# A hybrid SSM and attention trunk on eight cores: u leaves PSUM unscaled on ScalarE, and the inverse root is applied after the reordering

## The chip, the cores and the metric

The kernel runs on the 8 cores of one Trainium2 chip. The metric is the device time in microseconds of the slowest core. Each core computes the output for its own 128 of 1024 frames and repeats the work on everything that lies before them, so all cores run the same program on arrays of the same size.

## The reference

Two residual layers are applied to 16 learned meta tokens and 1024 frames of width 1024. The part that matters here is the input of the first (even) layer:

```
z = _rmsnorm(h, norm_g) @ w_in
q, k, v, g_sb, u, g_ssm = split(z)
y_sb  = stick_breaking(q, k, v) * silu(g_sb)
y     = gelu(s5_scan(u, ...))
y     = y * sigmoid(y @ w_glu + b_glu)
y_ssm = y * silu(g_ssm)
out   = concat(y_sb, y_ssm) @ w_out

_rmsnorm(x, g) = x * rsqrt(mean(x * x) + 1e-6) * g
```

`u` has 512 channels in 32 groups of 16. Each group drives a 64-dimensional complex state, `h_t = a h_(t-1) + B u_t`, over all positions. The inverse root `rsqrt(mean(x*x) + eps)` is one number for each position. The product with the weights is linear, so the number may be applied to z after the product.

## The kernel before, in words

The program has blocks one after another: the input stage (`input_stage`), the keys together with the stick-breaking attention (`key_stage`, `attention_stage`), and the odd layer. The change lies in the input stage, which takes the span's first 127 us.

**Weights.** A tile is 128 output columns with all 1024 inputs, 512 KB. Each tile passes three hands. SyncE loads it into one of two stages (`send_tiles`, L189), and its load waits until the remainder of the tile two places before has been taken. ScalarE rounds it to a high part, `w_hi` (`round_tile`, L204 to L209), into one of three slots, for which the product that last used the slot must be over. VectorE then takes the remainder, `w_lo` (`rest_tile`, L212 to L216). TensorE makes a product of a tile in 24 matmuls (`tile_product`, L230): high by high, high by low, low by high for 8 pieces of the contraction. The tiles of this stage come in the order u0 to u3, gs0 to gs3 (the gate of the SSM half), gb0 to gb3 (the gate of the attention half), v0, v1.

**The order of the work** is written out by hand for each engine. A list `order` (L415 to L420) gives TensorE's order and each product's PSUM bank in a ring of eight. A bank is free when the engine named for it has emptied it.

- TensorE: u in 12 products of 352 positions, keyed (tile, third), with three small groups `ms` between them; gs0 to gs3 with 208 positions each; gb0 to gb3, each followed by two groups of transposes `w1`; 16 products `v` (the state's input from the reordered u); 4 products `z`.
- `ms` (L622 to L629): a matrix of -1 times a diagonal of inverse roots lays a block's inverse roots, one per position, along the free dimension on all partitions. ScalarE copies them into `rinv` (`keep_factor`, L533). The roots come from ScalarE's sums of squares (`square_row`, `take_roots`), and VectorE inverts them and builds the diagonals (`invert`, L710).
- VectorE: `keep_u` (L740) multiplies each u product in PSUM by `rinv` and writes it to `uT`, with the 8 places of a group of eight positions apart (position 8c+j goes to row j, column c). The last third of a tile takes three instructions. The tensor operations of this stage share the helper line L680.
- ScalarE stores each finished `uT` tile to DRAM (L584), and GpSimd loads it back reordered as `uj` (`move_u`, L492 to L498): 16 partitions for each of the 8 places, 32 groups by 132 columns. Tiles u0 to u2 are moved together in 8 transfers, then u3 in 8.
- VectorE also computes, in between, the state's input matrix, `turn_inputs` (L854) in three calls with 2, 3 and 2 places, after which `ba_ready` lets TensorE transpose (`w1`); then it scales each gate by `rinv` (`scale_gate`, L762), takes remainders, and computes the output matrix (`turn_outputs`, L858). At the end it builds `bbd` (L884 to L889) and counts up `bb_kept`.
- ScalarE evicts the `v` products (L599), and before the first of them it waits for `bb_kept`, since `v` overwrites the matrix that `bbd` is copied from. The `z` products are evicted behind them (L608, L609). VectorE makes one last addition, and the block ends.

Of the kernel before, what the change touches and what calls it, by code (L numbers as in the profile page):

```python
# [21 lines left out]
ALU = mybir.AluOpType  # L22
# [340 lines left out]
def input_stage(nc, m, a, area):  # L363
# [14 lines left out]
    def block_rows(t):  # L378
# [15 lines left out]
    dcol = area.take("d_col", G)  # L394
    ar, ai = aneg, m.p["ai"]
# [7 lines left out]
    ones_set = m.sem("ones_set")  # L403
# [4 lines left out]
    u_moved, dt_ready, c_copied, ba_ready, ca_ready, uq_done, w3_moved, b_used = (  # L408
        m.sem(x) for x in ("u_moved", "dt_ready", "c_copied", "ba_ready", "ca_ready", "uq_done",
# [11 lines left out]
    for key in order:  # L421
        plan.add(key, {"ms": "roots", "u": "dve", "gs": "dve", "gb": "dve"}.get(key[0], "act"))
# [7 lines left out]
    u_parts, z_parts, bb_kept = m.sem("u_parts"), m.sem("z_parts"), m.sem("bb_kept")  # L430

    with nc.Block() as block:  # L432
        @block.sync
        def _(sp):
# [35 lines left out]
            sp.wait_ge(u_moved, 16 * 2 * TC)  # L470

        @block.gpsimd
        def _(pool):
# [18 lines left out]
            def move_u(t0, t1):  # L492

                for t in range(t0, t1):
                    pool.wait_ge(u_saved[t], 16)
                for j in range(TC):
                    pool.dma_start(m.uj[GC * j:GC * j + GC, 8 * t0:8 * t1, :],
                                 u_dram[t0:t1].rearrange("t (g c) j s -> j c (t g) s", c=GC)[j]).then_inc(u_moved, 16)  # L498
# [9 lines left out]
        def _(act):  # L508
# [24 lines left out]
            def keep_factor(j):  # L533
# [4 lines left out]
                               scale=-1.0).then_inc(ring.emptied["roots"], 1)  # L538
# [13 lines left out]
            x_high(5)  # L552
            keep_factor(0)
# [20 lines left out]
            for key in act_order:  # L574
# [3 lines left out]
                if key[0] == "u":  # L578
                    _, t, c = key
                    if t == NU and c == 0:  # L580
                        round_tile(m, act, TILE["gs2"])
                    if c == NCHUNK - 1:
                        ring.wait_emptied(act, n)
                        act.dma_start(u_dram[t], uT[t % NU]).then_inc(u_saved[t], 16)  # L584
                elif key[0] in ("gs", "gb"):
                    g, i = (4, key[1]) if key[0] == "gs" else (0, key[1])
                    if TILE["gs0"] + 3 + (i if g else i + 4) <= TILE["v1"]:
                        round_tile(m, act, TILE["gs0"] + 3 + (i if g else i + 4))
# [23 lines left out]
        def _(pe):  # L612
# [7 lines left out]
            for key in order:  # L620
                n = index[key]
                if key[0] == "ms":  # L622
                    ring.wait_free(pe, n)
                    for t in range(3 * key[1], 3 * key[1] + 3):
                        pe.wait_ge(laid, t + 1)
                        w, o = block_rows(t), P * (t % 3)
                        last = nc.tensor.matmul(ring.bank(n)[:, o:o + w], m.ones[0:w], diagonal[t % 3][0:w, 0:w], start=True,
                                                stop=True, skip_group_check=True)
# [47 lines left out]
        def _(dve):  # L676
# [63 lines left out]
            def keep_u(t, c):  # L740
                n = index["u", t, c]
                if c == 0 and t >= NU:
                    dve.wait_ge(u_saved[t - NU], 16)
                ring.wait_emptied(dve, index["ms", c])
                ring.wait_filled(dve, n)
                z = ring.bank(n)[:, 0:CHUNK].rearrange("p (c j) -> p c j", j=TC)
                w = m.rinv[:, CHUNK * c:CHUNK * (c + 1)].rearrange("p (c j) -> p c j", j=TC)
                s0 = META // TC + CHUNK * c // TC
                out = uT[t % NU].rearrange("p j c -> p c j")
                if c < NCHUNK - 1:  # L750
                    tt(out[:, s0:s0 + CHUNK // TC], z, w, ALU.mult).then_inc(ring.emptied["dve"], 1)
                else:

                    n0 = (CHUNK - 2 * META) // TC
                    mc = META // TC
                    tt(out[:, s0:s0 + n0], z[:, 0:n0], w[:, 0:n0], ALU.mult).then_inc(u_parts, 1)
                    tt(out[:, NSEQ:NCH], z[:, n0:n0 + mc], w[:, n0:n0 + mc], ALU.mult).then_inc(u_parts, 1)
                    dve.wait_ge(u_parts, 2 * (t + 1))
                    tt(out[:, 0:mc], z[:, n0 + mc:n0 + 2 * mc], w[:, n0 + mc:n0 + 2 * mc],
                       ALU.mult).then_inc(ring.emptied["dve"], 1)  # L760

            def scale_gate(key):  # L762
                n = index[key]
                ring.wait_filled(dve, n)
# [37 lines left out]
            keep_u(0, 0)  # L802
            keep_u(1, 0)
# [71 lines left out]
            for i, key in enumerate(gates):  # L875
# [6 lines left out]
                if i % 2:  # L882
                    turn_outputs(i, 2)
# [1384 lines left out]
```

## Time and profile before

| | |
|---|---|
| median of 3 runs | 461.61 us (461.33 to 462.28) |
| the profiled execution | 459.39 us |
| its span, slowest core (core 7) | 457.6 us (cores: 450.1 to 457.6) |
| TensorE busy | 387.6 us, 85% |
| VectorE busy | 345.2 us, 75% |
| ScalarE busy | 211.1 us, 46% |
| GpSimd busy | 70.0 us, 15% |
| granted TensorE clock, core 7 | 0.944 of full speed |

The profile is of one execution; its own time is 459.39 us, of which 1.8 us lie around core 7's span. Busy shares are means over stages that have different limits. Times below are from the start of the span of the core named.

### The profile page before, as it was taken

To read this page: it belongs to the slowest core of one execution; us is meant where nothing else is said; L and a number is where in the kernel's file an instruction comes from. 1 tells how busy PE (TensorE), PEld (TensorE's weight loads), DVE (VectorE), ACT (ScalarE), POOL (GpSimd) and SP (SyncE) were. 2 spreads that over 40 slices of the span, in tenths; PEclk is the share of its full clock that TensorE was granted. 3 is DMA by queue.
4 is the path that set the end of the run, shared out by engine and by line. 5 is a ranking of instruction groups with operands and counts; after the bars stand their busy time and mean duration, and the time that the engine had idled before them with its cause. 6 is when DMAs were issued, how large, how long until landed. Compare 5 with 4: busy or idle time off the path is not lost. (4 is left out here: it accounts for less than half of the span.)

```text
span 457.6 us, 7657 instructions; the slowest of 8 cores (450.1 to 457.6 us)
## 1 busy us (share of the span) xinstructions
PE 387.6 (85%) x3003; PEld 350.9 (77%) x3003; DVE 345.2 (75%) x709; ACT 211.1 (46%) x379; POOL 70.0 (15%) x73
## 2 busy tenths in 40 slices
PE   0899994985889998998899959899977978799677
PEld 0899994975889998997876936566876878699367
DVE  7776989599299998658760596999655999867790
ACT  5755412244622202534541536778354455737820
POOL 1000022200330400355620210322000210000000
PEclk9999997897999999999999979999989599979979
DMA  7995459940055110022100050100039457932021
GB/s 200 328 333 178 153 155 192 198 144 1 1 74 123 47 46 2 28 69 90 46 1 1 0 185 0 47 1 3 1 81 293 149 157 238 280 121 94 0 92 47
DMA packets 16852, 48.06 MB, mean 105 GB/s; under 512 B 5504, under 2 KB 6016, under 8 KB 16672
## 3 DMA queue, kind: packets, MB, share of 16 engines
q1 hardware_dynamic: 15472, 43.24, 31.9%
q0 software_dynamic: 768, 2.16, 3.1%
q10 hardware_dynamic: 576, 2.16, 1.4%
q8 instruction: 24, 0.39, 0.3%
q14 instruction: 12, 0.10, 0.1%
HBM read 43.69 MB, written 2.69 MB: 101 GB/s over the span
## 5 line engine op out<-in xcount | busy, mean ns | idle before, releaser
L230 PE MATMUL wide<-x_hi,w_hi_a 128*128 128x352 f32 (+1 forms) x216 | 69.0, 319 | 19.7 <-DVE w_lo_a L216 19.7
L230 PE MATMUL wide<-x_lo,w_hi_a 128*128 128x352 f32 (+1 forms) x216 | 68.0, 315 | 0.0
L230 PE MATMUL wide<-x_hi,w_lo_a 128*128 128x352 f32 (+1 forms) x216 | 68.0, 315 | 0.0
L230 PEld LDWEIGHTS wide<-x_hi,w_hi_a 128*128 128x128 f32 x216 | 42.9, 198 | 20.1 <-issue 13.1
L209 ACT ACTIVATE w_hi_a<-w_raw_a 128x1024 fp32r<-128x1024 f32 x32 | 33.4, 1051 | 31.7 <-PE bank L230 14.3
L1214 DVE RECIPROCAL squares<-squares 128x352 f32<-128x352 f32 (+1 forms) x16 | 34.0, 2123 | 14.6 <-ACT squares L1107 14.6
L230 PEld LDWEIGHTS wide<-x_lo,w_hi_a 128*128 128x128 f32 x216 | 42.9, 199 | 0.0
L230 PEld LDWEIGHTS wide<-x_hi,w_lo_a 128*128 128x128 f32 x216 | 42.8, 198 | 0.0
L216 POOL TENSOR_TENSOR w_lo_a<-w_raw_a,w_hi_a 128x1024 fp32r<-128x1024 f32 x13 | 32.7, 2520 | 61.8 <-ACT w_hi_a L209 61.7
L1018 PE MATMUL wide<-w_hi_a,x_hi 128*128 128x256 f32 (+1 forms) x104 | 29.3, 282 | 4.3 <-PEq L432 2.5
L216 DVE TENSOR_TENSOR w_lo_a<-w_raw_a,w_hi_a 128x1024 fp32r<-128x1024 f32 x19 | 23.6, 1243 | 9.6 <-ACT w_hi_a L209 9.6
L1018 PE MATMUL wide<-w_lo_a,x_hi 128*128 128x256 f32 (+1 forms) x104 | 29.3, 282 | 0.0
L1018 PE MATMUL wide<-w_hi_a,x_lo 128*128 128x256 f32 (+1 forms) x104 | 29.1, 280 | 0.0
L1507 DVE TENSOR_TENSOR_SCAN stick<-stick,zero 128x896 f32<-128x896 f32 (+2 forms) x12 | 25.7, 2142 | 1.2 <-ACT stick L1442 1.2
L995 POOL TENSOR_TENSOR squares_lo<-squares,squares_hi 128x352 fp32r<-128x352 f32 (+1 forms) x16 | 14.2, 887 | 74.3 <-ACT squares_hi L1098 72.7
L1331 PE MATMUL wide<-k_or_s,ca 128*128 128x512 f32 (+2 forms) x48 | 24.1, 627 | 0.8 <-ACT squares L1107 0.8
L216 DVE TENSOR_TENSOR w_lo_b<-w_raw_b,w_hi_b 128x1024 fp32r<-128x1024 f32 x16 | 20.3, 1298 | 5.3 <-ACT w_hi_b L209 5.3
L230 PE MATMUL bank<-x_hi,w_hi_a 128*128 128x352 f32 (+1 forms) x72 | 22.3, 310 | 0.7 <-DVE w_lo_a L216 0.7
L1018 PEld LDWEIGHTS wide<-w_hi_a,x_hi 128*128 128x128 f32 (+1 forms) x104 | 18.9, 182 | 4.8 <-issue 2.7
L230 PE MATMUL bank<-x_hi,w_lo_a 128*128 128x352 f32 (+1 forms) x72 | 22.0, 306 | 0.0
L230 PE MATMUL bank<-x_lo,w_hi_a 128*128 128x352 f32 (+1 forms) x72 | 22.0, 306 | 0.0
L1123 DVE TENSOR_TENSOR k_or_s<-k_or_s,s_rows 128x848 f32<-128x848 f32 (+6 forms) x28 | 20.5, 733 | 1.0
(375 smaller groups left out, 1066.7 us busy)
## 6 DMA issues: line engine op xcount, KB each, us to landing
w_raw_a<-w_even SPq DMA_DIRECT2D x24, 512.0 KB, 4.3
w_raw_b<-w_odd SPq DMA_DIRECT2D x12, 512.0 KB, 5.5
ca<-x_rows SPq DMA_DIRECT2D x8, 512.0 KB, 10.4
w_raw_a<-w_odd SPq DMA_DIRECT2D x6, 512.0 KB, 5.2
w_raw_b<-wo_odd SPq DMA_DIRECT2D x5, 512.0 KB, 4.3
x_ring<-x_cols SPq DMA_DIRECT2D x3, 704.0 KB, 9.7
k_or_s<-x_cols SPq DMA_DIRECT2D x3, 704.0 KB, 13.8
w_raw_a<-wo_even SPq DMA_DIRECT2D x4, 512.0 KB, 7.8
```

The source lines that it names most:

```text
L209: act.activation(m.split[m.split_of[i]][0], m.stage[m.stage_of[i]], ACT.Copy).then_inc(m.w_hi, 1)
L216: eng.tensor_tensor(lo, m.stage[m.stage_of[i]], hi.bitcast(F32), ALU.subtract).then_inc(lo_done(m, i)[0], 1)
L230: ins = nc.tensor.matmul(out, w[:, k], x[:, k, cols], start=(k == 0 and n == 0), stop=(k == KD - 1 and n == 2))
L995: pool.tensor_tensor(squares_lo[:, 0:w], squares[u % 2][:, 0:w], squares_hi[u % 2][:, 0:w].bitcast(F32), ALU.subtract).then_inc(sq_split, 1)
L1018: last = nc.tensor.matmul(out, x[:, k, cols], w[:, 0:2, k, :], start=(k == 0 and j == 0), stop=(k == KD - 1 and j == 2))
L1123: return dve.tensor_tensor(o, x, y, op)
L1214: dve.reciprocal(r, r).then_inc(inverted, 1)
L1331: nc.tensor.matmul(z[:, c], qd[:, i, :], m.kT[:, i // 3, c], start=True, stop=True, skip_group_check=True)
L1507: return dve.tensor_tensor_scan(back, back, zero.broadcast_to((P, n)), first, ALU.mult, ALU.add)
```

## The change

ScalarE now takes over `keep_u`. It copies each u product from PSUM to `uT` as it is, with no factor, and stores the tile itself behind the last third. The inverse root is applied after the reordering instead: `scale_u` on VectorE multiplies `uj` in place by `rinv_j`, in two parts, for tiles u0 to u2 (128 x 3168 elements) and for u3 (128 x 1056). On a partition of `uj` the factor depends on the place of eight, so it needs a layout of its own: `invert` builds a second matrix for each block of 128 positions (`picked`), and `ms` gets a second, short matmul for each block, whose result ScalarE copies into `rinv_j`. The semaphore for the reordered u is split in two, one for each move. The rounding of gs2 and gs3 on ScalarE now both stand behind the last u store, and VectorE takes the remainders of gs2 and gs3 ahead of the last `turn_inputs`. The call of `turn_inputs` with 3 places goes ahead of them.

```diff
+    picked = [m.vc0[:, GG + P * i:GG + P * (i + 1)].rearrange("p (j c) -> p j c", j=TC) for i in range(3)]
+    rinv_j = m.vc0[:, 3 * GG:3 * GG + NCH]
...
-        plan.add(key, {"ms": "roots", "u": "dve", "gs": "dve", "gb": "dve"}.get(key[0], "act"))
+        plan.add(key, {"ms": "roots", "u": "u", "gs": "dve", "gb": "dve"}.get(key[0], "act"))
...
+                act.activation(rinv_j[:, o + c * j:o + c * j + k], ring.bank(n)[:, 3 * P:3 * P + k], ACT.Copy).then_inc(
+                    ring.emptied["roots"] if j < 2 else factors, 1)
...
+            def keep_u(t, c):
+                n = index["u", t, c]
+                if c == 0 and t >= NU:
+                    act.wait_ge(u_saved[t - NU], 16)
+                ring.wait_filled(act, n)
...
+                if c < NCHUNK - 1:
+                    act.activation(out[:, s0:s0 + CHUNK // TC], z, ACT.Copy).then_inc(ring.emptied["u"], 1)
+                else:
...
+                    act.wait_ge(u_kept, 2 * (t + 1))
+                    ring.wait_emptied(act, n)
+                    act.dma_start(u_dram[t], uT[t % NU]).then_inc(u_saved[t], 16)
...
                     for t in range(3 * key[1], 3 * key[1] + 3):
-                        pe.wait_ge(laid, t + 1)
+                        pe.wait_ge(laid, 2 * (t + 1))
...
+                        last = nc.tensor.matmul(ring.bank(n)[:, o:o + w8], picked[t % 3][0:w].rearrange("p j c -> p (j c)"),
+                                                eights[0:w, 0:w8], start=True, stop=True, skip_group_check=True)
...
-                    if g2 == 0:
-                        pe.wait_ge(u_moved, 16 * 2 * TC)
+                    if g2 in (0, 4 * NU):
+                        pe.wait_ge(u_scaled, 1 if g2 == 0 else 2)
...
+                    dve.tensor_scalar(picked[t % 3][0:w], bc(of_eight[0:w], 2, GC), m.rrow[0:w, t:t + 1], None,
+                                      ALU.mult).then_inc(laid, 1)
...
-            keep_u(0, 2)
-            keep_u(1, 2)
             rest_tile(m, dve, TILE["gs1"])
-            keep_u(2, 2)
             turn_inputs(0, 2)
-            keep_u(3, 0)
-            keep_u(3, 1)
+            turn_inputs(2, 3)
             rest_tile(m, dve, TILE["gs2"])
-            keep_u(3, 2)
-            turn_inputs(2, 3)
+            rest_tile(m, dve, TILE["gs3"])
             turn_inputs(5, 2)
             dve.nop().then_inc(ba_ready, 1)
+
+            def scale_u(part, lo, hi):
+                dve.wait_ge(u_moved[part], 16 * TC)
+                dve.wait_ge(factors, 4)
+                ring.wait_emptied(dve, index["ms", 2])
+                tt(m.uj[:, lo:hi], m.uj[:, lo:hi], bc(rinv_j, 1, hi - lo), ALU.mult).then_inc(u_scaled, 1)
...
-                rest = TILE["gs0"] + 3 + i
+                rest = TILE["gs0"] + 4 + i
...
                 if i % 2:
                     turn_outputs(i, 2)
+                if i == 3:
+                    scale_u(0, 0, 8 * NU)
+                elif i == 5:
+                    scale_u(1, 8 * NU, G)
...
-            dve.wait_ge(u_moved, 16 * 2 * TC)
+            dve.wait_ge(u_scaled, 2)
             dve.tensor_copy(m.uq, m.uj[:, :, NCH - NYC:NCH]).then_inc(uq_done, 1)
```

Three places where instructions moved. The first is VectorE behind the remainder of gs1, before the change. `s_rows` with `inverse_root` is u's multiplication, `w_lo_a` a remainder, `k_or_s` and `x_ring` with `a_powers` are `turn_inputs`, `mix` is a gate.

```order
L680 TENSOR_TENSOR s_rows<-wide,inverse_root 128x44x8 x2
L216 TENSOR_TENSOR w_lo_a<-w_raw_a,w_hi_a 128x1024
L680 TENSOR_TENSOR s_rows<-bank,inverse_root 128x40x8
L680 TENSOR_TENSOR s_rows<-bank,inverse_root 128x2x8 x2
L680 TENSOR_TENSOR k_or_s<-k_or_s,a_powers 128x16x48
```

The same place in the change: the 3-place call has passed ahead, and two remainders stand together.

```order
L724 TENSOR_TENSOR k_or_s<-k_or_s,x_ring 128x16x48 x2
L216 TENSOR_TENSOR w_lo_a<-w_raw_a,w_hi_a 128x1024 x2
L724 TENSOR_TENSOR k_or_s<-k_or_s,a_powers 128x16x32
L724 TENSOR_TENSOR x_ring<-k_or_s,a_powers 128x512
L724 TENSOR_TENSOR k_or_s<-k_or_s,a_powers 128x16x32
```

The second is VectorE between the gates, in the change (`ca` is `turn_outputs`, `v_or_u` the reordered u). Before, no row wrote `v_or_u` here.

```order
L724 TENSOR_TENSOR ca<-ca,s_query 128x16x32
L724 TENSOR_TENSOR v_or_u<-v_or_u,s_query 128x3168
L724 TENSOR_TENSOR mix<-wide,inverse_root 128x208
L216 TENSOR_TENSOR w_lo_a<-w_raw_a,w_hi_a 128x1024
L724 TENSOR_TENSOR mix<-bank,inverse_root 128x208
```

The multiplication of 3168 elements stands ahead of the gate of gb0, and that of 1056 ahead of the gate of gb2.

The third is ScalarE at the last u products, in the change. Before, only a rounding stood ahead of the store, and one behind it.

```order
L561 ACTIVATE s_rows<-wide 128x44x8 x2
L564 ACTIVATE s_rows<-bank 128x40x8
L565 ACTIVATE s_rows<-bank 128x2x8
L566 ACTIVATE s_rows<-bank 128x2x8
L569 DMA u_reorder<-s_rows 128x1056
L209 ACTIVATE w_hi_a<-w_raw_a 128x1024 x3
```

The roundings of gs2, gs3 and gb0 now follow on the copies of u and the store.

## Rows read from the trace of the kernel before

**Rows 1.** Waits in the span's first 130 us, summed: us, times, longest

```profile
ACT w_hi_a L209 <- DMA w_raw_a<-w_even: 12.4, 4, 7.4
DVE w_lo_a L216 <- ACT w_hi_a L209: 9.6, 5, 3.5
```

**Rows 2.** Timeline of VectorE, core 7: start, us, what, [idle before <-releaser]

```profile
74.92 1.29 DVE L680 TENSOR_TENSOR k_or_s<-k_or_s,x_ring 128x512 f32<-128x512 f32 x2
...
87.04 1.23 DVE L216 TENSOR_TENSOR w_lo_a<-w_raw_a,w_hi_a 128x1024 fp32r<-128x1024 f32 x1 [3.54 <-ACT w_hi_a L209]
...
90.52 1.23 DVE L216 TENSOR_TENSOR w_lo_a<-w_raw_a,w_hi_a 128x1024 fp32r<-128x1024 f32 x1 [1.97 <-ACT w_hi_a L209]
...
98.26 1.23 DVE L216 TENSOR_TENSOR w_lo_a<-w_raw_a,w_hi_a 128x1024 fp32r<-128x1024 f32 x1 [0.95 <-ACT w_hi_a L209]
...
111.27 0.59 DVE L889 COPY uT<-k_or_s 64x256 f32<-64x256 f32 x2
```

**Rows 3.** Timeline of ScalarE, core 7, end of the stage

```profile
111.89 0.39 ACT L599 ACTIVATE k_or_s<-bank 128x264 f32<-128x264 f32 x1 [5.63 <-DVE uT L889]
...
125.27 0.59 ACT L609 ACTIVATE v_or_u<-wide 16x512 f32<-16x512 f32 x1
```

**Rows 4.** Timeline of VectorE, core 4: end of bbd, start of the next block

```profile
110.47 0.59 DVE L889 COPY uT<-k_or_s 64x256 f32<-64x256 f32 x2
127.50 1.99 DVE L1123 TENSOR_TENSOR s_rows<-k_or_s,a_powers 128x848 f32<-128x848 f32 x2 [0.31 <-PEq L432]
```

**Rows 5.** Timeline of VectorE, core 7: u's multiplications, the diagonals, turn_inputs

```profile
39.00 0.68 DVE L720 TENSOR_SCALAR ca<-ident,inverse_root_rows 128x128 f32<-128x128 f32 x3
...
44.71 1.45 DVE L680 TENSOR_TENSOR s_rows<-wide,inverse_root 128x352 f32<-128x352 f32 x2
...
66.94 0.95 DVE L680 TENSOR_TENSOR k_or_s<-k_or_s,a_powers 128x768 f32<-128x768 f32 x1
...
72.39 0.69 DVE L680 TENSOR_TENSOR k_or_s<-k_or_s,a_powers 128x512 f32<-128x512 f32 x1
```

**Rows 6.** Timeline of TensorE, core 7: an ms group, gs0, gs1, gs3

```profile
33.87 0.83 PE L627 MATMUL wide<-ca,ones 128*128 128x128 f32 x6
...
63.62 0.26 PE L230 MATMUL bank<-x_hi,w_hi_a 128*128 128x208 f32 x1
...
66.28 0.28 PE L230 MATMUL wide<-x_hi,w_hi_a 128*128 128x208 f32 x1
...
77.92 0.54 PE L230 MATMUL wide<-x_hi,w_hi_a 128*128 128x208 f32 x1 [6.12 <-DVE w_lo_a L216]
```

**Rows 7.** Timeline of ScalarE, core 7: a factor's copy, a store, the rounding of gs2

```profile
34.74 0.49 ACT L537 ACTIVATE inverse_root<-wide 128x384 f32<-128x384 f32 x1 [2.06 <-PE wide L627]
...
57.60 0.33 ACTq L584 DMA_DIRECT2D u_reorder<-uT  x1
63.82 1.06 ACT L209 ACTIVATE w_hi_a<-w_raw_a 128x1024 fp32r<-128x1024 f32 x1 [10.62 <-PE bank L230]
```

**Rows 8.** Timeline of GpSimd, core 7: the first move of u

```profile
65.29 4.85 POOL L497 DMA_DIRECT2D v_or_u<-u_reorder  x8 [62.53 <-DMA u_reorder<-uT]
```

**Rows 9.** DMA issues at 66 to 67, 77.5 to 78.6, 79.2 to 80, 88 to 88.9: us to landing

```profile
w_raw_a<-w_even SPq DMA_DIRECT2D x1, 512.0 KB, 5.9
...
w_raw_a<-w_even SPq DMA_DIRECT2D x1, 512.0 KB, 8.0
...
w_raw_a<-w_even SPq DMA_DIRECT2D x1, 512.0 KB, 10.0
...
w_raw_a<-w_even SPq DMA_DIRECT2D x1, 512.0 KB, 4.4
```

**Rows 10.** DMA queues from 75 to 85 us: packets, MB, share of 16 engines

```profile
q0 software_dynamic: 304, 0.91, 67.6%
q1 hardware_dynamic: 165, 0.61, 29.5%
```

**Rows 11.** Windows, core 7: us, PE, PEld, DVE, ACT, POOL busy, PEclk, DMA share, GB/s

```profile
75.00:85.00 10.00, 7.08 (x35) 7.08 (x35) 8.29 (x13) 1.70 (x3) 4.17 (x8) 0.52 1.04 170
```

More of the change, by code:

```diff
@@ L402, in input_stage @@
     consts, zi_sem, steps = (m.sem(x) for x in ("consts", "zeroed", "steps"))
-    ones_set = m.sem("ones_set")
+    u_moved = [m.sem("u_moved") for _ in range(2)]
+    ones_set, factors = m.sem("ones_set"), m.sem("factors")
     x_row_loaded = [m.sem("x_row_loaded") for _ in range(NROW)]
@@ L407, in input_stage @@
     u_saved = [m.sem("u_saved") for _ in range(4)]
-    u_moved, dt_ready, c_copied, ba_ready, ca_ready, uq_done, w3_moved, b_used = (
-        m.sem(x) for x in ("u_moved", "dt_ready", "c_copied", "ba_ready", "ca_ready", "uq_done",
+    dt_ready, c_copied, ba_ready, ca_ready, uq_done, w3_moved, b_used = (
+        m.sem(x) for x in ("dt_ready", "c_copied", "ba_ready", "ca_ready", "uq_done",
                            "w3_moved", "b_used"))
@@ L429, in input_stage @@
     last_tile = TILE["v1"]
-    u_parts, z_parts, bb_kept = m.sem("u_parts"), m.sem("z_parts"), m.sem("bb_kept")
+    z_parts, bb_kept, u_scaled, u_kept = m.sem("z_parts"), m.sem("bb_kept"), m.sem("u_scaled"), m.sem("u_kept")
     with nc.Block() as block:
@@ L469, in _ @@
             send_tiles(m, sp, last_tile + 2)
-            sp.wait_ge(u_moved, 16 * 2 * TC)
+            for part in u_moved:
+                sp.wait_ge(part, 16 * TC)
         @block.gpsimd
@@ L552, in _ @@
             x_high(5)
+            keep_u(0, 0)
+            keep_u(1, 0)
+            keep_u(0, 1)
             keep_factor(0)
@@ L557, in _ @@
             take_roots(1)
+            keep_u(1, 1)
+            keep_u(2, 0)
+            keep_u(2, 1)
             round_tile(m, act, TILE["u3"])
@@ L560, in _ @@
             square_row(6)
+            keep_u(0, 2)
             round_tile(m, act, TILE["gs0"])
@@ L579, in _ @@
                     _, t, c = key
-                    if t == NU and c == 0:
+                    if t < NU:
+                        continue
+                    keep_u(t, c)
+                    if c == NCHUNK - 1:
                         round_tile(m, act, TILE["gs2"])
-                    if c == NCHUNK - 1:
-                        ring.wait_emptied(act, n)
-                        act.dma_start(u_dram[t], uT[t % NU]).then_inc(u_saved[t], 16)
+                        round_tile(m, act, TILE["gs3"])
                 elif key[0] in ("gs", "gb"):
                     g, i = (4, key[1]) if key[0] == "gs" else (0, key[1])
-                    if TILE["gs0"] + 3 + (i if g else i + 4) <= TILE["v1"]:
-                        round_tile(m, act, TILE["gs0"] + 3 + (i if g else i + 4))
+                    if TILE["gs0"] + 4 + (i if g else i + 4) <= TILE["v1"]:
+                        round_tile(m, act, TILE["gs0"] + 4 + (i if g else i + 4))
                     ring.wait_emptied(act, n)
@@ L624, in _ @@
                     for t in range(3 * key[1], 3 * key[1] + 3):
-                        pe.wait_ge(laid, t + 1)
+                        pe.wait_ge(laid, 2 * (t + 1))
                         w, o = block_rows(t), P * (t % 3)
-                        last = nc.tensor.matmul(ring.bank(n)[:, o:o + w], m.ones[0:w], diagonal[t % 3][0:w, 0:w], start=True,
-                                                stop=True, skip_group_check=True)
+                        nc.tensor.matmul(ring.bank(n)[:, o:o + w], m.ones[0:w], diagonal[t % 3][0:w, 0:w], start=True,
+                                         stop=True, skip_group_check=True)
+                        o, w8 = 3 * P + P // TC * (t % 3), w // TC
+                        last = nc.tensor.matmul(ring.bank(n)[:, o:o + w8], picked[t % 3][0:w].rearrange("p j c -> p (j c)"),
+                                                eights[0:w, 0:w8], start=True, stop=True, skip_group_check=True)
                     last.then_inc(ring.filled, 1)
```

50 lines of the change are left out of this document (22 added, 28 removed).

## The prediction

> **What bounds the kernel now.** I read the summed waits first, then the timelines of VectorE, ScalarE and TensorE up to 130 us, then the DMA view of the weight loads. The waits show a loop [rows 1]: VectorE waits 9.6 us for ScalarE's rounding, ScalarE waits 12.4 us for tiles to load. A load is issued when VectorE has taken the remainder of the tile two places before, so a late remainder delays the load after next.
>
> VectorE's timeline shows what ends the stage. `ba_ready` comes at 74.92 + 1.29 = 76.2 us, and `bb_kept` at 111.27 + 0.59 = 111.86 us [rows 2]. ScalarE, idle for 5.63 us, starts its first v eviction at 111.89, and its last z eviction is over at 125.27 + 0.59 = 125.86 [rows 3]. The next block starts right behind. So **the stage ends some 15 us after `bb_kept`**, and `bb_kept` is the end of VectorE's own in-order list. TensorE is busy for 85% of the span, but here it isn't what ends last: it stands for 6.12 us before gs3 [rows 6] without the stage's end depending on it. A microsecond on VectorE's list ahead of `bb_kept` is one of the kernel's, since no later block waits for a point in time, only for this one.
>
> Of the 35.65 us from 76.2 to 111.86, VectorE waits 3.54 + 1.97 + 0.95 = 6.46 us for roundings [rows 2] and is at work for 29.2.
>
> **The change, part by part.** There are two stretches, up to `ba_ready` and from it to `bb_kept`, and a tail.
>
> *Up to `ba_ready`.* VectorE loses twelve evictions, eight at 1.45 / 2 = 0.73 us [rows 5] and four of three pieces, some 9 us. It gains nine small multiplications of the size of the diagonals, three for 0.68 us [rows 5], 2.0 us in all, and two small reductions. That looks like a gain of 6 us. But VectorE will spend most of it waiting, because before the last `turn_inputs` stand the remainders of gs2 and gs3, and these follow from TensorE and ScalarE:
>
> - TensorE's u products end at 63.62 [rows 6]. Each of three ms groups gets three more matmuls. The present ones, six rows a group, are busy for 0.83 us [rows 6]; the new ones write 16 columns in place of 128. The bounds are 0.2 and 0.8 us a group; I take 0.5, nearer to the same row count. That is 1.5 us. The last group also waits for six laid matrices in place of three, and for a root behind two sets of ScalarE's u copies: 0.4 us (bounds 0 and 1). Last u product: 65.5 us.
> - ScalarE copies the last third in three pieces. Its own copy of 384 columns takes 0.49 us [rows 7]; VectorE's write into places apart took 0.73 for 352 [rows 5]. With two short pieces the bounds are 0.6 and 1.0; I take 0.7. The store's issue is 0.33 [rows 7]. The rounding of gs2, 1.06 us, began at 63.82 right behind u3 [rows 7] and now ends at about 67.6. Its remainder takes 1.23 us [rows 2], to 68.9.
> - gs3 is rounded when gs0's product is over, 66.28 - 63.62 = 2.66 us [rows 6] behind 65.5, so at 68.2; rounded by 69.3, remainder over at 70.6.
> - The last `turn_inputs` took from 72.39 [rows 5] to 76.2, 3.8 us. `ba_ready` comes at **74.4, 1.8 us earlier**.
>
> *From `ba_ready` to `bb_kept`.* Work: 29.2 us, less gs3's remainder, which has moved ahead (1.2), plus `scale_u`. No row has 3168 elements. A tensor operation of 512 elements takes 0.69 us and one of 768 0.95 [rows 5], 1.02 ns for each further element, so 3168 take 0.95 + 2.4 = 3.4 us and 1056 take 1.2, together 4.6 us. Both stand in VectorE's list ahead of `bb_kept`, so they are paid in full: 29.2 - 1.2 + 4.6 = 32.6 us. Behind the first of them wait the gate of gb0, ScalarE's `silu` of it and the first `w1` evictions, and TensorE for those banks. `bb_kept` needs only gb3's gate of these.
>
> Waits: the load of gb0 is issued when gs2's remainder is over, at 68.9, and gb1's at 70.6. Now u0 and u1 are stored earlier, as ScalarE stores each as soon as it is copied. The move of u0 to u2, first issued at 65.29 [rows 8], begins when u2's store has landed; that is 2 to 5 us earlier, at 60 to 63. It isn't waited for in either kernel. But it will be in full swing when gb0 and gb1 are requested, with u3's store beside it. Before, gb0's load met the start of the move and landed in 5.9 us; the next two, requested 1.4 us apart in full swing, took 8.0 and 10.0; the one behind the moves took 4.4 [rows 9]. I take the pair for the new pair:
>
> - gb0 lands at 68.9 + 8.0 = 76.9 and is rounded at 78.0. VectorE is there at 74.8, so it waits 3.2 us.
> - gb1 lands at 70.6 + 10.0 = 80.6 and is rounded at 81.7. VectorE is there at 78.0 + 1.2 + 0.3 = 79.5 and waits 2.2 us.
> - gb2 and gb3 are requested at 79.2 and 82.9. They are needed at 87.0 (gb1's remainder from 81.7, `turn_outputs` for two places like the 3.8 us of `turn_inputs`, a gate) and at 88.5, so gb3, behind gb2 on one queue, costs about 1.0 us (bounds 0 and 2).
> - v1 waits for ScalarE as before, 0.95 us [rows 2].
>
> Together 7.4 us against 6.46. So `bb_kept` comes at 74.4 + 32.6 + 7.4 = 114.4 us against 111.86, **2.5 us later**.
>
> What the two queues did from 75 to 85 us is shown by their shares: q0, the move, had 67.6% of the engines' time, and q1, the tiles, 29.5% [rows 10]. The Trainium skill (DMA: Bandwidth & Descriptors, Queues, rings and completion order) has each DMA engine take turns between the queues that have work, a packet at a time; the trace agrees in that the tiles, on a queue of their own, are slowed by the move. By the page's rule, with the move, u3's store and the tiles as three queues, a tile's 2.5 us of engine time (0.52 MB at the row's 2.95 us for 0.61 MB) at a third of the turns is an estimate of some 9 us for gb0, and of 1 us more in the sum.
>
> *The tail.* From `bb_kept` to the next block's first row it is 15.1 us on core 7 (111.86 to 126.95) and 127.50 - 111.06 = 16.4 on core 4 [rows 4], with the same work. In the change, TensorE stands between gb2 and gb3 and again before the v products, so I expect the slower kind: +0.7 us (bounds -0.3 and +1.5).
>
> **Sum:** +2.5 + 0.7 = +3.2 us. The profiled execution's 459.39 us becomes 462.6. It stands 2.2 us under the median of 461.61, and against that the forecast is **464.8 us**.
>
> **The rivals.**
>
> *The loads are hidden (faster).* The one mechanism on the other side: the stores and the move start earlier, so the crowd on the DMA queues has thinned by 69 us, and gb0 and gb1 land in 4.4 us, as the load behind the moves did [rows 9]. gb0 would be rounded at 74.4, just when VectorE gets there, and gb1 at 76.1. Then only v1's 0.95 us of waits are left, and `bb_kept` comes at 74.4 + 32.6 + 1.0 = 108.0, 3.9 us earlier; with the tail, -3.2 us and 458.4 us. It decides from a landing of under 6 us for gb0 and 7 for gb1. For it speaks that three stores and a tile no longer go out within 3 us at 55 to 58. Against it: the move of 1.6 MB takes until far behind 75 us, and u3's store is as late as before. Chance 0.15.
>
> *No change that can be told.* The landings come halfway, or two of the sizes (ms groups, copies) are at their low bounds: `bb_kept` within 1 us of the old time, about 461.6. A measurement of this kernel tells 0.2% (0.9 us) from no change. Chance 0.10.
>
> *A slow TensorE behind the scaling (worse).* `scale_u` ahead of gb0's gate holds a bank and w1's evictions until some 99 us (gb3's remainder to 90.7, `turn_outputs` 3.8, scaling 3.4, the gate). gb3's product then starts at 99 to 101 after a long stand, and the clock may be at its 1.2 GHz level, as it was for most of 75 to 85 us, behind the stand before gs3 (granted 0.52) [rows 11]. Its gate, the v products and the z products shift, and the tail grows to 18 us while `bb_kept` comes at 115 or later: +6 us, 467.6. Against it: the products that lie between have slack of their own until 114. Chance 0.15.
>
> That ScalarE doesn't relieve VectorE at all is ruled out by the order of instructions: the twelve evictions are gone from VectorE's list.
>
> **How the numbers follow.** The forecast, slower by about 3 us with its own range of +1 to +5.5, has 0.60. Slower in all: 0.60 + 0.15 = 0.75, within 0.2%: 0.10, faster: 0.15. The range goes from 460.8, which leaves out most of the hidden loads, to 468.2, above the slow TensorE. It leaves out some 0.2. Its low end takes in u products and copies at their low bounds.
>
> **What would show it.** VectorE's rows `v_or_u<-v_or_u,s_query` at 3.4 and 1.2 us, between the gates. The last u product at about 65.5, `ba_ready` near 74.4. Waits of VectorE for `w_hi_a` of about 3 and 2 us behind the gates of gs0 and gs1, with loads of 8 and 10 us. The copy into `uT` over at about 114.4, and the next block at about 130. TensorE without the stand before gs3, but with one between gb2 and gb3. I am wrong if `bb_kept` comes before 112: then the loads were not slowed, or the wait moved to where I counted none. I am wrong in size if ScalarE's strided copies take far over 0.7 us, or the second `ms` matmuls cost more than 0.8 us a group.

## The result and the profile after

| | before | the change |
|---|---|---|
| median | 461.47 us (459.71 to 462.28, 4 runs) | 468.41 us (465.18 to 479.66, 4 runs) |
| the profiled execution | 459.39 us | 468.26 us |
| its core spans | 450.1 to 457.6, mean 454.5 | 455.6 to 466.5, mean 460.7 |

The ratio is 1.0132, with a 95% interval of 1.007 to 1.0195: slower by some 6 us. In some runs, as in that of 479.66 us, one die was granted a lower clock; they count in the medians but not in the ratios, of which there is none where too few other runs are left, and core spans are compared only on dies whose four cores were all granted at least 0.925 of TensorE's clock.

The summed waits of the first 130 us, core 1 (the slowest), are the counterpart of [rows 1]. Both ends of the loop have grown, VectorE's wait by 5.2 us and ScalarE's by 6.5:

```profile
ACT w_hi_a L209 <- DMA w_raw_a<-w_even: 18.9, 5, 10.2
DVE w_lo_a L216 <- ACT w_hi_a L209: 14.8, 8, 5.7
```

VectorE's timeline on the same core, answering to [rows 2, 4]: first the remainders of gs2 and gs3, then the end of the last `turn_inputs`, the later remainders with their waits, the two multiplications of the reordered u, the copy that ends `bb_kept`, and the next block.

```profile
69.62 2.50 DVE L216 TENSOR_TENSOR w_lo_a<-w_raw_a,w_hi_a 128x1024 fp32r<-128x1024 f32 x2 [2.52 <-ACT w_hi_a L209]
...
74.56 1.29 DVE L724 TENSOR_TENSOR k_or_s<-k_or_s,x_ring 128x512 f32<-128x512 f32 x2
...
82.18 1.23 DVE L216 TENSOR_TENSOR w_lo_a<-w_raw_a,w_hi_a 128x1024 fp32r<-128x1024 f32 x1 [5.74 <-ACT w_hi_a L209]
...
84.81 1.23 DVE L216 TENSOR_TENSOR w_lo_a<-w_raw_a,w_hi_a 128x1024 fp32r<-128x1024 f32 x1 [1.13 <-ACT w_hi_a L209]
...
91.57 1.23 DVE L216 TENSOR_TENSOR w_lo_a<-w_raw_a,w_hi_a 128x1024 fp32r<-128x1024 f32 x1 [1.39 <-ACT w_hi_a L209]
...
98.57 3.46 DVE L724 TENSOR_TENSOR v_or_u<-v_or_u,s_query 128x3168 f32<-128x3168 f32 x1
...
109.67 1.26 DVE L724 TENSOR_TENSOR v_or_u<-v_or_u,s_query 128x1056 f32<-128x1056 f32 x1
...
117.71 0.59 DVE L918 COPY uT<-k_or_s 64x256 f32<-64x256 f32 x2
...
134.47 1.99 DVE L1152 TENSOR_TENSOR s_rows<-k_or_s,a_powers 128x848 f32<-128x848 f32 x2 [0.31 <-PEq L436]
```

`ba_ready` comes at 74.56 + 1.29 = 75.85 us, `bb_kept` at 117.71 + 0.59 = 118.30, the next block at 134.47. The multiplications take 4.7 us, and gb0's remainder, the one at 82.18, is waited for by itself for 5.74 us. ScalarE shows why: it stands for 10.23 us until gb0's tile has landed.

```profile
59.54 0.82 ACT L561 ACTIVATE s_rows<-wide 128x352 f32<-128x352 f32 x1 [1.67 <-PE wide L230]
...
67.14 0.75 ACT L564 ACTIVATE s_rows<-bank 128x320 f32<-128x320 f32 x1 [2.98 <-PE bank L230]
...
67.70 0.24 ACT L566 ACTIVATE s_rows<-bank 128x16 f32<-128x16 f32 x1
68.03 0.33 ACTq L569 DMA_DIRECT2D u_reorder<-s_rows  x1
68.45 1.06 ACT L209 ACTIVATE w_hi_a<-w_raw_a 128x1024 fp32r<-128x1024 f32 x1 [0.51 <-ACT s_rows L566]
...
81.09 1.06 ACT L209 ACTIVATE w_hi_a<-w_raw_a 128x1024 fp32r<-128x1024 f32 x1 [10.23 <-DMA w_raw_a<-w_even]
```

The DMA view of the issues from 68 to 71 us (KB, us to landing) has gb0's load and u3's store beside it. The load is the slower for it: [rows 9] had 5.9 us for gb0's load and 8.0 for gb1's. The store is not, it took 11.4 us on core 7 before.

```profile
u_reorder<-s_rows ACTq DMA_DIRECT2D x1, 528.0 KB, 12.2
w_raw_a<-w_even SPq DMA_DIRECT2D x1, 512.0 KB, 10.1
```

GpSimd issued the move 3.6 us earlier than in [rows 8], while gb0's load was requested later, at 70.9 us and not between 66 and 67 [rows 9]. So the load meets the move in full swing and no longer its start (e3 tests this):

```profile
61.66 4.84 POOL L502 DMA_DIRECT2D v_or_u<-u_reorder  x8 [58.90 <-DMA u_reorder<-uT]
```

TensorE no longer stands before gs3 as in [rows 6], but for 5.66 us before gb0, for 5.50 behind the long multiplication, and for 4.09 before the last v products:

```profile
83.46 0.54 PE L230 MATMUL wide<-x_hi,w_hi_a 128*128 128x208 f32 x1 [5.66 <-DVE w_lo_a L216]
102.45 1.09 PE L657 MATMUL wide<-ident,k_or_s 128*128 128x128 f32 x4 [5.50 <-DVE mix L724]
...
118.87 1.16 PE L703 MATMUL bank<-v_or_u,x_ring 128*64 128x132 f32 x8 [4.09 <-ACT k_or_s L640]
```

The last of these was there before as well, with 3.61 us on core 7.

**All kernels in one table.** Each term is the mean over 8 cores of the profiled execution (e9: cores 0 to 5), in us from the span's start, taken from VectorE's timeline. "Waits" are VectorE's idle times over 0.3 us between `ba_ready` and `bb_kept`, "work" is the rest between them, "tail" goes from `bb_kept` to the next block. "Spans" is the mean core span minus that of the kernel before on the same chip, over all executions (standard error 0.1 to 0.3 us on either side, 0.6 for e10); for the change it is its profiled execution against that of before.

| kernel | `ba_ready` | waits | work | `bb_kept` | tail | next block | spans |
|---|---|---|---|---|---|---|---|
| before | 76.8 | 4.7 | 29.2 | 110.7 | 15.8 | 126.5 | 0 |
| the change | 75.5 | 9.0 | 32.8 | 117.3 | 15.8 | 133.1 | +6.1 |
| e1, again | 75.6 | 8.5 | 32.7 | 116.9 | 15.5 | 132.4 | +5.3 |
| e2, no scaling | 75.3 | 8.6 | 28.7 | 112.6 | 15.3 | 127.9 | +1.8 |
| e3, move held | 75.8 | 12.9 | 32.6 | 121.3 | 15.6 | 136.9 | +10.2 |
| e4, move cut | 75.2 | 4.0 | 32.7 | 111.9 | 15.7 | 127.6 | +1.2 |
| e5, scaling on GpSimd | 75.2 | 8.0 | 37.7 | 120.9 | 15.8 | 136.7 | +11.0 |
| e6, e5 with the cut move | 77.6 | 1.4 | 34.9 | 113.9 | 16.1 | 130.0 | +4.5 |
| e7, before, gs3 earlier | 77.8 | 8.2 | 28.0 | 114.0 | 15.9 | 130.0 | +4.0 |
| e8, no second `ms` | 73.0 | 9.4 | 32.7 | 115.1 | 15.3 | 130.4 | +5.6 |
| e9, before, move cut | 77.2 | 2.7 | 29.3 | 109.2 | 15.6 | 124.8 | -1.7 |
| e10, cut but late | 75.5 | 6.1 | 32.7 | 114.3 | 15.6 | 129.9 | +3.4 |
| e11, e7 with the cut move | 78.1 | 2.2 | 28.1 | 108.4 | 15.7 | 124.1 | -1.9 |
| e12, e9 again | 76.7 | 2.9 | 29.2 | 108.8 | 15.3 | 124.1 | -1.5 |

Between before and the change the terms are -1.3 + 4.3 + 3.6 + 0 = +6.6 us at the next block, and the spans say +5.3 to +6.1. Next block and spans agree within 1.0 us for every kernel but e8, where the block says +3.9 and the spans +5.6; the terms are of one execution each, and no finer split than that is safe.

### The profile page after: what moved, and what is told of

Same layout as the page of the kernel before. It is cut to its first block and busy times, and to the rows that moved or that the text cites. A ratio compares the mean times of both kernels' runs of the same rounds, so it can differ in the third digit from the quotient of the medians.

```text
span 466.5 us, 7714 instructions; the slowest of 8 cores (455.6 to 466.5 us)
## 1 busy us (share of the span) xinstructions
PE 394.8 (85%) x3021; PEld 358.9 (77%) x3021; DVE 343.6 (74%) x702; ACT 219.9 (47%) x403; POOL 69.9 (15%) x73
## 5 line engine op out<-in xcount | busy, mean ns | idle before, releaser
L230 PE MATMUL wide<-x_hi,w_hi_a 128*128 128x352 f32 (+1 forms) x216 | 70.9, 328 | 19.6 <-DVE w_lo_a L216 19.6
L230 PE MATMUL wide<-x_lo,w_hi_a 128*128 128x352 f32 (+1 forms) x216 | 70.0, 324 | 0.0
L230 PE MATMUL wide<-x_hi,w_lo_a 128*128 128x352 f32 (+1 forms) x216 | 69.8, 323 | 0.0
L230 PEld LDWEIGHTS wide<-x_hi,w_hi_a 128*128 128x128 f32 x216 | 44.7, 207 | 19.9 <-issue 14.1
L230 PEld LDWEIGHTS wide<-x_lo,w_hi_a 128*128 128x128 f32 x216 | 44.9, 208 | 0.0
L230 PEld LDWEIGHTS wide<-x_hi,w_lo_a 128*128 128x128 f32 x216 | 44.8, 207 | 0.0
L216 POOL TENSOR_TENSOR w_lo_a<-w_raw_a,w_hi_a 128x1024 fp32r<-128x1024 f32 x13 | 32.7, 2525 | 62.4 <-ACT w_hi_a L209 62.4
L1024 POOL TENSOR_TENSOR squares_lo<-squares,squares_hi 128x352 fp32r<-128x352 f32 (+1 forms) x16 | 14.1, 879 | 76.9 <-ACT squares_hi L1127 75.3
L1125 ACT ACTIVATE squares<-k_or_s 128x352 f32<-128x352 f32 x12 | 5.9, 492 | 30.8 <-DVE k_or_s L1152 30.0
```

The source lines that it names most:

```text
L216: eng.tensor_tensor(lo, m.stage[m.stage_of[i]], hi.bitcast(F32), ALU.subtract).then_inc(lo_done(m, i)[0], 1)
L230: ins = nc.tensor.matmul(out, w[:, k], x[:, k, cols], start=(k == 0 and n == 0), stop=(k == KD - 1 and n == 2))
L1024: pool.tensor_tensor(squares_lo[:, 0:w], squares[u % 2][:, 0:w], squares_hi[u % 2][:, 0:w].bitcast(F32), ALU.subtract).then_inc(sq_split, 1)
L1125: act.activation(squares[u % 2][:, 0:w], dst, ACT.Square).then_inc(squared, 1)
```

## The experiments

**e1: the change once more.** No edit.

> The changed kernel again, as the ground for the three beside it. Expected: 1.010 to 1.016 of the kernel before (some 466 to 469 us), bb_kept at 115.7 to 119 us over the cores, VectorE's wait for gb0's rounding 4.7 to 6.1 us.

Measured: 472.34 us median of 4 (467.49 to 475.71), no ratio; the spans say +5.3 us. The terms up to `bb_kept` are those of the first profile within half a microsecond and the next block comes 0.7 us earlier, so one profile of this kernel can carry the argument.

**e2: without the two multiplications.** u stays unscaled.

```diff
-                tt(m.uj[:, lo:hi], m.uj[:, lo:hi], bc(rinv_j, 1, hi - lo), ALU.mult).then_inc(u_scaled, 1)
+                dve.nop().then_inc(u_scaled, 1)
```

> The changed kernel without the two multiplications of the reordered u (u stays unscaled; the waits and everything else stay). Theory A (the stage ends by VectorE's list, and both multiplications are paid in full): bb_kept 4.6 us earlier than in the changed kernel, on every core, and the whole 4 to 5 us faster than it, near 1.003 of the kernel before. Theory B (the copies on ScalarE and the longer ms groups hold TensorE, which ends the stage): bb_kept may move, but the next block starts less than 1.5 us earlier. Theory C (the loads set VectorE's list, and waits fill what work is taken away): less than 2 us.

Measured: ratio 1.0004 (0.9953 to 1.0055), `bb_kept` 4.3 us earlier than in e1, spans 3.5 us shorter. The work falls by 4.0 us, the waits stay at 8.6. So of their 4.7 us some 4 are paid at `bb_kept` and 3.5 in the spans, a little less than the 4 to 5 us expected, and they make up over half of the loss. The waits have nothing to do with them.

**e3: the first move held back until gb1's tile has landed.**

```diff
+            wait_tile_loaded(m, pool, TILE["gb1"])
             move_u(0, NU)
```

> The changed kernel with the first move of u held by GpSimd until the tile gb1 has landed. Theory A (the earlier move is what slows the loads of gb0 and gb1): gb0 lands in 4 to 6 us instead of 10, the wait of 4.7 to 6.1 us for it falls under 1.5, gb2 and gb3 get some of the slowness instead (up to 3 us), bb_kept 2 to 5 us earlier. Theory B (loads of these tiles are slow at this point whatever the move does, for all cores read at once): landings stay at 8 to 10 us and nothing changes.

Measured: ratio 1.0251 (1.015 to 1.0353). The wait for gb0 was 0.65 to 1.1 us, so the move was what had slowed its load. But no time was won: `bb_kept` came 4.4 us later than in e1, as the later waits grew to 7.4 to 12.6 us. On core 7 the remainder before the long multiplication, gb3's, now has the long wait, and the load issued between 80 and 90 us took 13.9 us, with q0, the moves, at 73.4% of the engines' time (DMA view, 80 to 90 us):

```profile
97.55 1.23 DVE L216 TENSOR_TENSOR w_lo_a<-w_raw_a,w_hi_a 128x1024 fp32r<-128x1024 f32 x1 [9.77 <-ACT w_hi_a L209]
```

```profile
q0 software_dynamic: 279, 0.91, 73.4%
...
w_raw_a<-w_even SPq DMA_DIRECT2D x1, 512.0 KB, 13.9
```

The part of the expectation that held the collision to be a matter of gb0 and gb1 alone fell: in the change and here alike, a tile loaded beside the uncut move pays.

**e4: the change, with the first move cut in three.** Each tile of u is moved as soon as it is stored: 32 transfers of 66 KB in place of 8 of 198 KB and 8 of 66.

```diff
-            move_u(0, NU)
+            for t in range(NU):
+                move_u(t, t + 1)
...
-                dve.wait_ge(u_moved[part], 16 * TC)
+                dve.wait_ge(u_moved[part], 16 * TC * (1 if part else NU))
```

> The changed kernel with the first move cut in three, each part of eight transfers sent as soon as its tile of u is stored (from about 52 us instead of 61). Theory A (collision in time): two thirds of the move are over by 66 us, gb0 lands in 6 to 8 us instead of 10, bb_kept 2 to 4 us earlier. Theory B (the move's rate is bound by something that does not let it finish sooner, and its tail lies on the loads all the same): gb0's landing stays at 9 to 10 us, bb_kept within 1 us of the changed kernel.

Measured: ratio 1.0018 (0.995 to 1.0086), waits 4.0 us in place of 8.5, `bb_kept` 5.0 us earlier, spans 4.1 us shorter. It is the largest recovery of any edit. gb0's load landed in 3.3 to 5.2 us on the eight cores, where the change had 9.1 to 10.5, and gb1's in 4.9 to 8.6. This is gb0's on core 0 (DMA view, 68 to 71 us):

```profile
w_raw_a<-w_even SPq DMA_DIRECT2D x1, 512.0 KB, 3.6
```

GpSimd starts 9.7 us earlier on core 0 than the change on core 1:

```profile
51.98 4.31 POOL L502 DMA_DIRECT2D v_or_u<-u_reorder  x8 [49.23 <-DMA u_reorder<-s_rows]
58.65 8.33 POOL L502 DMA_DIRECT2D v_or_u<-u_reorder  x16 [2.35 <-DMA u_reorder<-s_rows]
```

Two things changed at once here, the start and the form of the transfers. e10 parts them.

**e5: both multiplications on GpSimd, behind the second move.**

```diff
+                pool.wait_ge(u_moved[part], 16 * TC)
+                pool.tensor_tensor(m.uj[:, lo:hi], m.uj[:, lo:hi], bc(rinv_j, 1, hi - lo), ALU.mult).then_inc(u_scaled, 1)
```

> The changed kernel with both multiplications on GpSimd, the move in one piece as in the change. Theory A: as e2_noscale, bb_kept at 111 to 114 us, within 0.3% of the kernel before. Theory B (GpSimd's multiplication slows VectorE's tensor operations beside it): VectorE's rows between the gates are longer than 0.69 us for 512 elements, and bb_kept is over 114.

Measured: ratio 1.0227 (1.0125 to 1.0329), and by the spans, +11.0 us, the slowest of all. VectorE was freed of 4.7 us and lost 9.5. GpSimd's and VectorE's timelines of core 7:

```profile
84.71 9.28 POOL L513 TENSOR_TENSOR v_or_u<-v_or_u,s_query 128x3168 f32<-128x3168 f32 x2
```

```profile
84.39 10.69 DVE L216 TENSOR_TENSOR w_lo_a<-w_raw_a,w_hi_a 128x1024 fp32r<-128x1024 f32 x1 [1.13 <-ACT w_hi_a L209]
```

A remainder that takes 1.23 us everywhere else took 10.69: it began at 84.39, GpSimd at 84.71 ran until 93.99, and the remainder ended at 95.08. It is the same on all eight cores: the remainder takes 10.52 to 10.99 us, and each time it had begun before GpSimd did. The Trainium skill (SBUF — State Buffer, Who interferes with whom) states that a VectorE instruction with two SBUF inputs contends with a GpSimd instruction that reads SBUF; both are of this kind here, and the trace agrees.

**e6: e5 with the cut move of e4.**

> The changed kernel with the first move cut in three as in e4_split, and both multiplications of the reordered u done by GpSimd instead of VectorE. Without the multiplications (e2_noscale) bb_kept came about 4 us earlier, and with the cut move about 5 us. Theory A (the two add up, since the one is work in VectorE's list and the other waits in it): bb_kept at 107 to 108.5 us, some 3 us ahead of the kernel before, time 0.992 to 0.996 of it. GpSimd's remainders take 2.5 us for 1024 elements here, so 3168 should take about 7.8 us and 1056 about 2.6, over before 100 us. Theory B (GpSimd's work or the v products behind it become the end): bb_kept at 108 but the tail over 17 us, no gain.

Measured: ratio 1.0113 (0.9976 to 1.0249), spans +4.5 us, against +1.2 for e4. The waits are down to 1.4 us, yet the work is 34.9, and on cores 4 and 5 the stall falls ahead of `ba_ready` (84.5 and 85.7 us). The two gains don't add up, because the stall of some 9 us eats the slack that the faster loads gave.

**e7: the kernel before, with gs3 rounded behind u3's store and its remainder taken ahead of the last `turn_inputs`.** Nothing else of the change.

```diff
+                        if t == NU:
+                            round_tile(m, act, TILE["gs3"])
...
             turn_inputs(2, 3)
+            rest_tile(m, dve, TILE["gs3"])
             turn_inputs(5, 2)
...
-                rest = TILE["gs0"] + 3 + i
+                rest = TILE["gs0"] + 4 + i
```

> The kernel before with the reordering alone: gs3 is rounded right behind u3's store and its remainder taken ahead of the last turn_inputs, everything else as before (u's multiplications stay on VectorE, ahead of the move). Theory A (VectorE's list and the loads): ba_ready 1.2 us later, gb1's load is requested some 4 us earlier but meets the move more fully, so bb_kept within 1.5 us of the kernel before, and the stand of TensorE of 6.1 us before gs3 is gone without any gain from that. Theory B (that stand costs time): 2 us or more faster.

Measured: ratio 1.0067 (1.0025 to 1.0109), spans +4.0 us. `bb_kept` came 3.3 us later than before, more than the 1.5 us expected. On core 5 TensorE's stand before gs3, 6.13 us before (6.12 on core 7 [rows 6]), has gone over into three of 1.86, 2.45 and 3.69 us before three gate products, and the earlier gs3 bought nothing. The remainder taken earlier asks for gb1's tile earlier, in the middle of the moves. That load took 12.1 us on core 5 (DMA view, 75 to 78 us), and VectorE waited 7.61 us for it:

```profile
w_raw_a<-w_even SPq DMA_DIRECT2D x1, 512.0 KB, 12.1
```

```profile
88.06 1.23 DVE L216 TENSOR_TENSOR w_lo_a<-w_raw_a,w_hi_a 128x1024 fp32r<-128x1024 f32 x1 [7.61 <-ACT w_hi_a L209]
```

**e8: the change without the second `ms` matmuls and their matrices.** The factors per place are then not computed (ScalarE copies others in their place).

```diff
-                        last = nc.tensor.matmul(ring.bank(n)[:, o:o + w8], picked[t % 3][0:w].rearrange("p j c -> p (j c)"),
-                                                eights[0:w, 0:w8], start=True, stop=True, skip_group_check=True)
...
-                    dve.tensor_scalar(picked[t % 3][0:w], bc(of_eight[0:w], 2, GC), m.rrow[0:w, t:t + 1], None,
-                                      ALU.mult).then_inc(laid, 1)
```

> The changed kernel without the second, short matmuls of the ms groups and the matrices for them (u is scaled by wrong factors: the first columns of the laid roots stand in for the layout per place of eight). Theory A: the last u product ends 1.5 to 2.2 us earlier (at 64 to 65.5 us instead of 65.7 to 67.4), ba_ready by as much. bb_kept gains at most that, and less where the loads take it back: gb0 and gb1 are requested earlier in the move. Theory B (the ms groups are hidden): no change before ba_ready.

Measured: ratio 1.0089 (1.0049 to 1.0128). u's products end (gs0's begins) at 64.1 us in the mean in place of 66.6, as early as before the change (64.2), and `ba_ready` comes 2.6 us earlier. Of this 1.8 us is left at `bb_kept`, as the wait for gb0 takes the rest (5.8 to 7.3 us). The spans, +5.6 us, show none of it, and no run says where it went.

**e9: the kernel before, with the cut move alone.** The edit of e4, with one semaphore.

```diff
-            move_u(0, NU)
+            for t in range(NU):
+                move_u(t, t + 1)
...
-            dve.wait_ge(u_moved, 16 * 2 * TC)
+            dve.wait_ge(u_moved, 16 * (NU + 1) * TC)
```

> The kernel before with nothing but the first move of u cut in three, each part sent when its tile of u is stored (from about 58 us instead of 65.3). The cut move took 4.5 us out of the changed kernel. Theory A (the move's tail on the tile loads is what VectorE waits for, in the kernel before too): VectorE's waits of 2.9 to 6.5 us ahead of bb_kept fall to 1 to 3, bb_kept at 107 to 109.5 us instead of 109.3 to 111.9, time 0.993 to 0.998 of the kernel before, and so ahead of both kernels. Theory B (the kernel before has no collision worth the name): within 0.2%.

Measured: ratio 0.9839 (0.9755 to 0.9923), but it rests on two runs of this kernel, 457.39 and 456.89 us, against five of the kernel before from 461.97 to 466.96 us; the spans say -1.7 us.

**e10: the change with the cut move, but none sent before all three tiles are stored.** The form of e4 at about the start time of the change.

```diff
+            for t in range(NU):
+                pool.wait_ge(u_saved[t], 16)
             for t in range(NU):
                 move_u(t, t + 1)
```

> The changed kernel with the first move cut in three as in e4_split, but sent only when all three tiles are stored, at about 61 us as in the change. It tells the start from the form. Theory A (the earlier start is the gain of e4_split): bb_kept at 115 to 118 us, as in the changed kernel, gb0 landing in 9 to 10 us. Theory B (transfers of one tile, 66 KB, take less time of the DMA engines for the same bytes than those of three tiles, 198 KB): bb_kept at 111.5 to 113.5, gb0 landing in 5 to 7 us.

Measured: 476.27 us median, no ratio; the spans say +3.4 us, between e1 (+5.3) and e4 (+1.2), and the waits are 6.1 us, between 8.5 and 4.0. `bb_kept`, at 114.3 us, lies between the two theories. So each of the two, form and start, gives about half, within the 0.6 us of e10's spans. gb0's load landed in 6.4 to 8.2 us over the cores and gb1's in 8.4 to 10.6. u3's store, 12.2 us in the change, took 4.4 on core 3 (DMA view, 68 to 71 us):

```profile
u_reorder<-s_rows ACTq DMA_DIRECT2D x1, 528.0 KB, 4.4
```

The cut form is also spread in time. GpSimd needs 0.5 to 0.6 us to issue a transfer. The eight of the first move take it 4.84 us in the change, the 32 of both moves here 16.80:

```profile
61.42 16.80 POOL L502 DMA_DIRECT2D v_or_u<-u_reorder  x32 [58.67 <-DMA u_reorder<-uT]
```

e10 doesn't tell the smaller transfers from this slower supply.

What the form does can be read in the DMA view from 58 to 80 us. First the change (core 1), then e10 (core 3); columns: packets, MB, share of 16 engines; q0 is the moves, q1 the tiles.

```profile
q0 software_dynamic: 512, 1.62, 62.1%
q1 hardware_dynamic: 281, 1.06, 15.3%
```

```profile
q0 software_dynamic: 811, 1.75, 45.2%
q1 hardware_dynamic: 423, 1.55, 25.8%
```

In 22 us of 16 engines, 352 us, a packet of the move held its engine for 0.621 x 352 / 512 = 0.43 us in the change and for 0.452 x 352 / 811 = 0.20 in e10, while it carried 3.2 and 2.2 KB. Per MB that is 135 and 91 us of engine time: the cut form moved more bytes in less of it. Over the eight cores the share of q0 is 62.1 to 66.3% in the change and 39.6 to 48.5% in e10. The tiles got 1.55 MB through in place of 1.06, though core 1 is at the low side of the change's 0.93 to 1.56 MB. The Trainium skill (DMA: Bandwidth & Descriptors, Queues, rings and completion order) states that an engine changes queues only when a whole packet is drained, so a tile's packet would wait out one of the move's each turn. That tiles land sooner beside the shorter packets agrees with it.

The form is not all that sets this time. The kernel before sends the first move in the same eight transfers of 198 KB, and there (core 7, 62 to 84 us) a packet held its engine for 0.520 x 352 / 512 = 0.36 us:

```profile
q0 software_dynamic: 512, 1.62, 52.0%
```

Over its cores it is 0.32 to 0.36 us, against 0.43 to 0.46 in the change. Why the same move is dearer in the change, and why the cut one is cheaper than both, no run here shows.

**e11: e7 with the cut move.**

> The kernel before with the reordering alone (e7_order) and the first move cut in three. e7_order had VectorE wait 6.7 to 7.7 us for gb1's rounding. Theory A (that wait is the move's): it falls under 2.5 us, bb_kept at 106.5 to 109 us instead of 113 to 115. Theory B (gb1's load is late for another reason, such as ScalarE's order): the wait stays over 5 us.

Measured: the profiled execution 458.86 us, no ratio; spans -1.9 us. The order that cost 4.0 us costs nothing once the moves are cut, and the earlier gs3 still gives nothing beyond e9 (-1.7) and e12 (-1.5).

**e12: e9 once more, as the candidate that beats both kernels.**

> The kernel before with the first move of u cut in three, once more, since the first time gave few undisturbed executions. If its gain is the shorter wait for the weight loads alone, the copy into `uT` is over at 108 to 111 us (before: 109.3 to 111.9), the waits of VectorE between `ba_ready` and it are 2 to 4 us (before: 2.9 to 6.5), the undisturbed cores' spans are 1 to 2.5 us shorter than those of the kernel before on the same chip, and the ratio is 0.994 to 0.998. If the 0.984 of the first time was a gain of the whole program, the ratio is again below 0.99 and the spans are over 4 us shorter. If it was scatter, the ratio is 1.0 and the spans agree.

Measured: 457.66 us median of 12 against 459.08 of 17, ratio 0.9963 (0.9944 to 0.9982), spans -1.5 us. The kernel before with its move cut is faster than both; the 0.984 of e9 was scatter of few runs. VectorE, core 2, where the same core had waits of 2.77 and 1.09 us for the same two tiles before, and core 7 3.54 and 1.97 [rows 2]:

```profile
85.14 1.23 DVE L216 TENSOR_TENSOR w_lo_a<-w_raw_a,w_hi_a 128x1024 fp32r<-128x1024 f32 x1 [1.17 <-ACT w_hi_a L209]
...
87.22 1.23 DVE L216 TENSOR_TENSOR w_lo_a<-w_raw_a,w_hi_a 128x1024 fp32r<-128x1024 f32 x1 [0.57 <-ACT w_hi_a L209]
```

## Why the prediction held, and where it was off

The direction and the reason held; the size was too small: +3.2 us forecast, +5.3 to +6.1 in the spans. The median of 468.41 us lies 0.2 us above the range; by the ratio, 1.0132 x 461.47 = 467.6, the change is near its upper end. Point by point:

- **What ends the stage.** `bb_kept` did: over all kernels the tail is 15.3 to 16.1 us, while `bb_kept` moves by 13. The tail of the change is that of before, 15.8, so the +0.7 us was not there. TensorE stood where it was said to (5.50 and 4.09 us), and for 5.66 us before gb0, which was not foreseen.
- **Up to `ba_ready`: -1.8 us forecast, -1.3 measured.** u's products end 2.4 us later in the mean of cores, at 66.6 in place of 64.2 (1.9 forecast). e8 shows that the second matmuls, with their matrices, are all of it. ScalarE's copies of a last third took 67.14 to 67.94, 0.8 us, against 0.7.
- **Work: +3.4 forecast, +3.6 measured.** 3.46 + 1.26 = 4.7 us for the multiplications against 4.6; the extrapolation per element carried. e2 confirms that they are paid.
- **Waits: +0.9 forecast, +3.2 measured core against core, +4.3 in the mean of cores.** This is the term that was mis-sized, and within it the first line, the load of gb0. It was given the 8.0 us of the nearest row and took 10.1, beside a move that also held the DMA engines longer than before (e10), and it was asked for at 69.62 + 1.25 = 70.9 us in place of 68.9. The wait for it was 5.74 us against 3.2, and gb2, put at none, had 1.39. The waits for gb1 (1.13 against 2.2) and gb3 were below. e4 and e10 show the mechanism: with the move cut, the waits are at 4.0 us, less than before the change, though which property of the cut move does it is open. The prediction's other figure for this load, some 9 us by the packet turns of the Trainium skill (DMA: Bandwidth & Descriptors, Queues, rings and completion order), came nearer to 10.1, but not by its working: 2.5 us at a third of the turns is an estimate of 7.5 us, below the row's 8.0, and what made 9 of it isn't said there.
- The waits of before were read on one core, and this understated what would be added: core 7, with its 6.46 us, waits longest of all, where the mean is 4.7.
- **Rivals.** The hidden loads needed gb0 to land in under 6 us and gb1 in under 7. The change had 9.1 to 10.5 for both. e4 comes nearest, with gb0 under 6 us on all cores and gb1 under 7 on four, and there the kernel is 1.2 us slower, not 3.2 faster: the waits fell to 4.0, not to 1.0. The slow TensorE has the number nearest to the result, 467.6, but not by its mechanism, as the tail didn't grow. Its clock did fall: behind the stand of 5.66 us it was granted at 0.51, the 1.2 GHz level, from 80 to 90 us, and from 100 to 105 behind that of 5.50, as the rival had it, where core 7 had 1.00 before. The mean granted clock of the eight cores fell by 0.007, and the tail shows none of it (windows of core 1, PEclk third from last):

```profile
80.00:90.00 10.00, 6.54 (x31) 6.54 (x32) 6.62 (x10) 3.93 (x5) 4.17 (x8) 0.51 0.81 177
100.00:105.00 5.00, 2.54 (x12) 2.40 (x13) 4.06 (x5) 2.66 (x6) 0.00 (x0) 0.51 0.11 18
```

What was not separated: the loss by spans of the order alone (+4.0) and of the multiplications (+3.5) exceed the whole, so that the rest of the change, VectorE freed of twelve evictions, gives back some 2 us or the parts overlap in the waits. No run moved the evictions alone.

## What to carry to other kernels

Freeing an engine also moves the requests for data that hang on it; look first at what else is on the DMA queues at the new time, and cut a bulk transfer into pieces that start as soon as each is ready. Time freed ahead of a wait for a load goes in part into that wait (0.8 of 2.6 us in e8), while an instruction added ahead of the point that ends the stage is paid nearly in full (some 4 of 4.7 us in e2). Take the terms of a sum from several cores, not from the slowest one.

## What the hardware showed that was not expected

- A GpSimd multiplication of 128 x 3168 and one of 128 x 1056, 9.3 us together, stopped a VectorE operation beside them for all of that time (10.69 against 1.23 us).
- The same move of u0 to u2 took very different times of the DMA engines. Eight transfers of 198 KB held them for 135 us per MB in the change (core 1) and 113 in the kernel before (core 7), and transfers of 66 KB for 91 in e10 (core 3); u3's store beside them took 12.2, 11.4 and 4.4 us.
- ScalarE's copy of 352 elements from PSUM to places apart took 0.82 us, that of 384 to adjacent ones 0.49 [rows 7].
